# Attention factors moved from the probabilities to the diagonals of the matrices that turn them

### What does this kernel compute?

```python
p_s = masked_softmax(s_s, causal)            # exp(s - max) / sum
o_s = einsum('bqghk,...->bqghd', p_s, v_slc)
p_w = masked_softmax(s_w, causal)
o_w = einsum('bqghk,...->bqghd', p_w, v_win)
o = gate0 * o_c + gate1 * o_s + gate2 * o_w  # gates: sigmoid, one per token, head and branch
return o @ w_o
```

### What was edited?

VectorE no longer writes `prob`. It multiplies the identity by the four factors of a unit into `spread_cf`, four diagonal matrices of 128x128, in two buffers. The turn becomes a product of `prob` with the diagonal of its head and branch, which transposes and scales at once. VectorE waits for the turn two units back before it writes a diagonal again.

```diff
+        spread_cf = [at(f"spreadcf{i}", [P, 4, P], F32, R + 32 + 2 * i) for i in range(2)]
...
                 j, tb = UNITS[u]
                 v.wait_ge(n_e, u + 1)
-                keys = P * (tb + 1)
                 st.do(dv.reciprocal(cf[:, u, :], sm[:, u, :]))
                 st.do(dv.tensor_tensor(cf[:, u, :].rearrange("p (e b) -> p e b", e=2),
                                        cf[:, u, :].rearrange("p (e b) -> p e b", e=2), gates[:, tb, 2 * j:2 * j + 2, 1:3], ALU.mult))
-                p_ = prob[u % 2][:, :, :, :].rearrange("p e b k -> p (e b) k")[:, :, 0:keys]
-                st.tell(dv.tensor_tensor(p_, p_, cf[:, u, :].unsqueeze(2).to_broadcast([P, 4, keys]), ALU.mult), T["pr"])
+                if u >= 2:
+                    v.wait_ge(n_pT_ps, u - 1)
+                st.tell(dv.tensor_tensor(spread_cf[u % 2][:, :, :], ident[:, :].unsqueeze(1).to_broadcast([P, 4, P]),
+                                         cf[:, u, :].unsqueeze(2).to_broadcast([P, 4, P]), ALU.mult), T["pr"])
...
                 for n, (e, br, kb) in enumerate(blocks(tb)):
-                    ins = tr(ps[:, 4 + n // 4, P * (n % 4):P * (n % 4) + P], prob[u % 2][:, e, br, P * kb:P * kb + P], ident[:, :])
+                    ins = mm(ps[:, 4 + n // 4, P * (n % 4):P * (n % 4) + P], prob[u % 2][:, e, br, P * kb:P * kb + P],
+                             spread_cf[u % 2][:, 2 * e + br, :], start=True, stop=True)
                 ins.then_inc(n_pT_ps, 1)
```

### What does the profiler show before the change?

The page is one execution under the profiler, slowest core; times in us unless marked ns, Lnnn a source line. Parts: engine busy times, 40 slices in busy tenths (PEclk is TensorE's granted clock), DMA queues, the critical chain, the costliest instruction groups (busy, mean ns, idle before and its releaser), DMA issues.

```text
span 905.0 us, 18131 instructions
## 1 busy us (share of the span) xinstructions
PE 819.3 (91%) x7723; PEld 713.3 (79%) x7723; DVE 667.8 (74%) x735; ACT 420.9 (47%) x597; POOL 114.8 (13%) x180
## 2 busy tenths in 40 slices
PE   0598999899999899999999899978679899999997
PEld 0497898789887599999997798945457699999975
DVE  4897985889788699999996656776763777555553
ACT  3269433554463644444444644146553554444441
POOL 8500011634321300000000222000000000000000
PEclk9799999999999999999999999968979999999999
DMA  8942234432161869999991597450002378556541
GB/s 317 341 151 93 93 95 154 173 97 96 50 213 48 296 229 372 372 378 372 380 364 64 197 273 216 175 186 1 1 1 93 111 278 282 189 190 191 189 154 46
DMA packets 71839, 170.20 MB, mean 188 GB/s; under 512 B 5432, under 2 KB 6736, under 8 KB 71760
## 3 DMA queue, kind: packets, MB, share of 16 engines
q1 hardware_dynamic: 68784, 160.75, 51.1%
q0 software_dynamic: 2416, 7.15, 2.7%
q10 hardware_dynamic: 560, 1.14, 0.3%
HBM read 166.42 MB, written 1.05 MB: 185 GB/s over the span
## 4 chain that ended last, share of the span: by engine, by line
PE 56%; DVE 30%; ACT 6%; DMA 3%; issue 3%; ACTq 0%; POOL 0%; DVEq 0%; POOLq 0%
DVE wlo L1060 9%; PE ps L1674 5%; PE ps L1676 5%; PE ps L1678 5%; PE ps L1663 5%; PE ps L1666 5%; PE ps L1665 5%; DVE acc L1355 5%; PE ps L1779 2%; DVE acc L999 2%; PE ps L1604 2%; PE ps L1606 2%; PE ps L1607 2%; ACT whi L606 1%; DVE prob L1462 1%
## 5 line engine op out<-in xcount | busy, mean ns | idle before, releaser
L1060 DVE TENSOR_TENSOR wlo<-raw,whi 128x2048 fp32r<-128x2048 f32 (+1 forms) x98 | 216.1, 2205 | 54.5 <-ACT whi L606 52.3
L606 ACT ACTIVATE whi<-raw 128x2048 fp32r<-128x2048 f32 (+1 forms) x98 | 179.9, 1843 | 134.6 <-DMA raw<-in_mlp_down_dram 91.2
L1663 PE MATMUL ps<-ghi,whi 128*128 128x256 f32 x576 | 163.7, 284 | 3.9 <-DVE wlo L1060 2.0
L1666 PE MATMUL ps<-ghi,wlo 128*128 128x256 f32 x576 | 163.1, 283 | 0.0
L1665 PE MATMUL ps<-glo,whi 128*128 128x256 f32 x576 | 163.1, 283 | 0.0
L1663 PEld LDWEIGHTS ps<-ghi,whi 128*128 128x128 f32 x576 | 110.5, 192 | 6.9 <-issue 4.8
L1665 PEld LDWEIGHTS ps<-glo,whi 128*128 128x128 f32 x576 | 110.6, 192 | 0.6 <-issue 0.2
L1666 PEld LDWEIGHTS ps<-ghi,wlo 128*128 128x128 f32 x576 | 110.6, 192 | 0.0
L1674 PE MATMUL ps<-whi,hidhi 128*128 128x512 f32 x256 | 100.9, 394 | 2.4 <-DVE wlo L1060 2.4
L1676 PE MATMUL ps<-whi,hidlo 128*128 128x512 f32 x256 | 99.8, 390 | 0.0
L1678 PE MATMUL ps<-wlo,hidhi 128*128 128x512 f32 x256 | 99.7, 389 | 0.0
(11 more groups left out here) (351 smaller groups left out, 1608.2 us busy)
## 6 DMA issues: line engine op xcount, KB each, us to landing
raw<-in_mlp_up_dram SPq DMA_DIRECT2D x32, 1024.0 KB, 5.8
raw<-in_mlp_down_dram SPq DMA_DIRECT2D x32, 1024.0 KB, 5.2
raw<-in_ada_w_dram SPq DMA_DIRECT2D x24, 1024.0 KB, 5.6
late<-in_ada_w_dram SPq DMA_DIRECT2D x24, 1024.0 KB, 9.8
late<-in_kv_ada_w_dram SPq DMA_DIRECT2D x8, 1024.0 KB, 9.2
raw<-in_kv_w_dram SPq DMA_DIRECT2D x6, 1024.0 KB, 5.4
raw<-in_rw_k_dram SPq DMA_DIRECT2D x4, 1024.0 KB, 9.9
raw<-in_rw_r_dram SPq DMA_DIRECT2D x4, 1024.0 KB, 5.0
```

The costliest lines, as they stand in the source:

```text
L606: ins = sc.activation(whi[i][:, ks, :], raw[i][:, :].rearrange("p (k n) -> p k n", k=4)[:, ks, :], ACT.Copy)
L1060: ins = dv.tensor_tensor(wlo[i][:, ks, :], raw[i][:, :].rearrange("p (k n) -> p k n", k=4)[:, ks, :], whi[i][:, ks, :].bitcast(F32), ALU.s ...
L1663: mm(out_, whi[b][:, k, cols], hi[:, k0 + k, :], start=(first and k == 0 and m % 2 == 0), stop=False, skip_group_check=True)
L1666: ins = mm(out_, wlo[b][:, k, cols], hi[:, k0 + k, :], start=False, stop=False, skip_group_check=True)
```

### What were the times without the change?

| | |
|---|---|
| median of 3 runs | 908.92 us (904.04 to 910.52) |
| the profiled execution: time, span | 906.71 us, 905.0 us |
| busy in the span: TensorE, VectorE, ScalarE, GpSimd | 819.3, 667.8, 420.9, 114.8 us |
| granted TensorE clock, mean of the span | 0.967 |
| stretch 604 to 678 us: TensorE, VectorE, ScalarE busy | 56.86, 51.29, 44.35 of 74 us |
| the same stretch: granted TensorE clock | 0.83 |
| turns of eight blocks that stand on the chain of waits | 6 of 8 |

### Did it help?

The kernel needs nearly the same time, 0.48% less.

| | before | after |
|---|---|---|
| median of 20 runs | 909.46 us (904.04 to 917.38) | 905.46 us (898.57 to 908.33) |
| ratio, 95% interval | 1 | 0.9952 (0.9935 to 0.9970) |
| the profiled execution: time, span | 906.71, 905.0 us | 906.09, 904.3 us |
| busy in the span: TensorE, VectorE | 819.3, 667.8 us | 827.6, 663.1 us |
| first eight-block turn to the projection | 72.79 us | 68.55 us |

The account below looks back on a forecast made before the run. No engine was taken as full; the attention units' loop of waits between VectorE, TensorE and ScalarE sets the time. 908.9 - 4.3 (scaling) + 6 (turns) = 910.6 us; with some clock return, 910 us predicted, range 904.5 to 916.5.

Parts of the forecast that it names:

- The saving: VectorE's scaling in the eight long attention units: 0.54 us less each, 4.3 us in all, nearly all on the path.
- The doubled turn: TensorE's eight-block turn: 0.9 to 1.1 us longer as two passes, six of eight on the chain of waits, 6 us more.
- The clock's return of 2 to 3 us: TensorE in the attention units: busier, it could keep its clock; one or two dips vanishing gives back 2 to 3 us.
- The prediction's sum: Whole kernel: 908.9 us less 4.3 for VectorE's scaling plus 6 for TensorE's turns, 910.6 us.
- its likeliest case: Whole kernel: 910 us, with 2 to 3 us possibly back from TensorE's clock; within 1% had chance 0.86.
- The way to 921 us: Eight long units: clock dips stay, doubled turns cost 2.0 us more each, +12 us; slower by over 1% had chance 0.09.

### Why was the prediction wrong?

**What decided the time.** The main cause of the gain of 0.48% is VectorE's shorter scaling. With the short scaling and the old one-pass turn (a kernel that leaves the factors out of the result) the time was 0.9923 of before (0.9893 to 0.9953), 7.0 us less; with the long scaling and the new two-pass turn it was 1.003 (1.0004 to 1.0056), 2.7 us more. The change is the sum of both: -7.0 + 2.7 = -4.3 us, and the measured ratio of 0.9952 is -4.4 us.

**The saving was sized at 4.3 us, eight long scalings shorter by 0.54 us each, and measured 7.0 us (4.3 to 9.7).** Its own part was right. Call a piece the time from the start of one eight-block turn to the next, a long and a short unit, numbered from the first such turn on; the last piece ends at the projection. Where the granted clock was 1.00, a piece went from 9.45 to 8.92 us, by the 0.53 us of one long scaling, whether the turn had one pass or two, and eight of them are 4.3 us. The prediction put at nothing what the shorter scaling does to TensorE's clock. Over all timed executions the granted clock of the whole span was 0.9675 on average before (35 executions) and 0.9734 with short scaling and the one-pass turn (12), with a standard error of at most 0.0014 each. In the traces of these two, the stretch from the first eight-block turn to the projection went from 72.79 to 67.03 us, 5.8 us less. Seven long scalings in it are 3.7 us, and the other 2.0 us are nearly all in two pieces in which the clock rose: the last, which has no long scaling in it, from 5.24 us at 0.66 to 3.70 at 1.00, and the sixth, from 9.81 at 0.69 to 8.87 at 0.81. It is the same between the two kernels with the two-pass turn: the third piece took 10.87 us at 0.84 with long scaling and 9.25 us at 1.00 with short, and the last piece 6.26 at 0.73 against 4.65 us at 1.00: 1.6 us each, of which only 0.53 us of the first is scaling. At 1.00 TensorE has 2.4 GHz throughout, and not in part 1.2.

With filler transposes behind the outputs, work that nobody reads and that held the clock nearly throughout, short scaling was worth only 2.1 us (give or take 3.2), and 4.2 us in the traces; the whole change came to 0.1 us (give or take 3.3). That the clock makes up the 2.7 us beyond VectorE's own 4.3 is thus supported by the traces, by the clocks of all executions and by the filler kernels, but the intervals are wide, and a saving of 4.3 us is the edge of what the times allow.

How the shorter scaling keeps the clock is not shown. It shortens TensorE's wait ahead of the long turn, which is the bracket in these lines: two long turns before, the same two with short scaling and one pass, and the same two in the kernel after.

```profile
625.52 1.42 PE L2144 MATMUL ps<-ident,prob 128*128 128x128 f32 x8 [2.59 <-DVE prob L1462]
654.12 1.97 PE L2144 MATMUL ps<-ident,prob 128*128 128x128 f32 x8 [2.59 <-DVE prob L1462]
...
626.53 1.97 PE L2146 MATMUL ps<-ident,prob 128*128 128x128 f32 x8 [2.05 <-DVE spreadcf L1463]
653.53 1.96 PE L2146 MATMUL ps<-ident,prob 128*128 128x128 f32 x8 [2.06 <-DVE spreadcf L1463]
...
629.29 2.05 PE L2146 MATMUL ps<-spreadcf,prob 128*128 128x128 f32 x16 [1.40 <-DVE spreadcf L1463]
656.11 2.05 PE L2146 MATMUL ps<-spreadcf,prob 128*128 128x128 f32 x16 [1.42 <-DVE spreadcf L1463]
```

The clock in the pieces that begin there was 0.82 and 0.69 before, 0.83 and 0.81 with short scaling alone, and 1.00 in both only in the kernel after, with both parts of the change. The length of the wait does not decide alone: with long scaling and two passes, waits of 1.92 and 1.93 us were followed by 0.84 and 1.00.

**The doubled turn was sized at 6 us and cost 2.7 us (0.4 to 5.1), net of what it gave back through the clock.** The size of the turn was right: eight blocks went from 1.09 to 2.05 us at full clock. How many of them are paid was wrong, and this is the step that failed first of all, with the size of the saving as the second. The prediction took six long turns from the chain of waits and charged each in full, as if nothing ran beside them. In a piece that VectorE decides, the longer turn is hidden: the scores behind it ended at 623.80 us and VectorE was free for them only at 624.03. With short scaling, four pieces had a clock of 0.99 to 1.00 with one and with two passes, and there the difference was between -0.15 and +0.02 us. The pieces that paid are the first, at a clock of 0.77, 9.19 to 10.49 us, and the last, behind which nothing is left to hide in, 3.70 to 4.65 us. In the third TensorE is busy without a gap, and its clock rose from 0.83 to 1.00 for no more than 9.30 to 9.25 us; in the sixth it rose from 0.81 to 1.00 and the piece fell from 8.87 to 8.31 us. In the traces the second passes thus come to 68.55 - 67.03 = 1.5 us with short scaling and 75.14 - 72.79 = 2.4 us with long; with filler transposes on both sides and the clock near 1.00 they come to 2.4 us, and to 2.0 us (give or take 3.3) in the times. The chain itself could have warned. Before, it had this (start us, us, what):

```profile
616.07 1.11 PE ps L2144 x8
...
617.24 1.25 ACT prob L941 x7
```

It reads as if the exponentials waited for the turn. The timeline of the same moment shows them begin ahead of its end, just behind VectorE's negated maxima:

```profile
616.07 1.09 PE L2144 MATMUL ps<-ident,prob 128*128 128x128 f32 x8 [0.90 <-DVE prob L1462]
616.77 0.17 DVE L1439 TENSOR_SCALAR nm<-mx 128x4 f32<-128x4 f32 x1
616.97 0.37 ACT L941 ACTIVATE prob<-ps,nm 128x128 f32<-128x128 f32 x1 [0.42 <-DVE nm L1439]
```

With the turn at 2.05 us and the long scaling as before, that piece still took 9.45 us.

**The clock's return of 2 to 3 us** was named in the prediction, and credited to a busier TensorE. The added passes alone did raise the clock, from 0.84 to 0.93 in the traces from the first eight-block turn to the projection and from 0.9675 to 0.9711 over all executions, but it still fell to 0.84 and 0.73 in two pieces, and the time rose: what they gave back was less than they cost. What the shorter scaling gave back came at no cost. The Trainium skill, TensorE: Matmul & The Clock Gate, section "Part 4: PE-mode transpose", says of transposes that the full clock "doesn't engage" for them, as they do not count as TensorE being busy in the same way. By that rule replacing transposes by products would have been the gain, and filler transposes would have held nothing. Here the clock did rise with the replacement, which also doubled the records, but the time did not gain: replacing them alone cost 0.3%. And against the rule, filler transposes in the kernel before gave 0.997 (0.9946 to 0.9995) with the clock at 1.00 in the same stretch as with filler products, the third piece taking 8.84 us in both against 9.36 us at 0.82 without. The filler transposes stood among other products, so nothing is shown for transposes by themselves.

**The outcome.** The prediction's sum came to +1.7 us and its likeliest case to +1, slower, and the change was -4.4 us, faster. Both terms were off in the same direction, the saving by 2.7 us and the turn by 3.3 us, and either of them put right would have given a faster kernel: -4.3 + 2.7 = -1.6 us, or -7.0 + 6 = -1.0 us. The range of 904.5 to 916.5 held the 905.46 us, near its lower end. The way to 921 us, cold and doubled turns in all eight units, did not occur: in the profiled execution only the first long turn ran at the lower clock, at 3.78 us.

### What carries over to other kernels?

A step on the chain of waits tells what ended last, not that more of it will be paid: before charging an added microsecond, look in the timeline for the next consumer's own start, and count only the turns that it waits for. Where two engines take turns in a loop and TensorE's clock dips in it, time taken off the other engine can be worth more than its own length, here 7.0 us (4.3 to 9.7) for 4.3; where filler already held the clock, that surplus was not seen. Work moved from the engine that the loop waits for into another's slack can pay even if it grows on the way: in a piece at full clock VectorE was busy 7.72 of 9.45 us and TensorE 6.21, and 4.3 us of VectorE's work went for 96 further passes on TensorE.

### What was not expected of the hardware?

Work that nobody reads made the kernel faster: filler transposes on TensorE, added to the kernel before, gave 0.997 (0.9946 to 0.9995); filler products gave 0.9984 (0.9961 to 1.0007), which is not clear of no change. In the traces, a loop of two units that took 9.36 us at a granted clock of 0.82 took 8.84 us at 1.00 with either. An f32 product of 128x128 blocks leaves two records and took 0.26 us each in a row of eight on average (2.05 us), an f32 transpose one record and 0.14 us (1.09 us), 1.9 times less. The Trainium skill, TensorE: Matmul & The Clock Gate, section "Terms", calls the transpose mode four times faster for FP32; the traces of this kernel show 1.9.
